# Late norms of a fused transformer kernel: the diagonal scale moves to ScalarE, a table load and a bank wait move back, a branch product is split

## The diff under test

VectorE no longer writes the diagonal of the late norms: it ends with the reciprocal, and ScalarE writes the two blocks, at a place of its own in each stage. The dummy square root comes after the high parts instead of ahead of them. The convolution waits for its gate bank after the two upper products. The last branch product a is done in two halves, with the first branch product b between them.

```diff
                 def up(phase, e, q, turn, i):
                     pe.wait_ge(*before_turn(f"sc_up{q}", turn))
-                    pe.wait_ge(*before_turn(f"sc_gate{q}", turn))
                     for h in range(2):
                         feature(bank(f"sc_up{q}")[:, h * S:(h + 1) * S], phase, e + h, i,
                                 2 if phase == "sc_head" and h == 0 else None)
+                    pe.wait_ge(*before_turn(f"sc_gate{q}", turn))
                     feature(bank(f"sc_gate{q}")[:, 0:S], phase, e + 2, i)
...
-                def branch_a(j):
+                def branch_a(j, halves=range(2)):
-                    pe.wait_ge(*before_turn(f"bra{j}"))
-                    for n in range(2):
+                    if 0 in halves:
+                        pe.wait_ge(*before_turn(f"bra{j}"))
+                    for n in halves:
...
-                    last.then_inc(*fills(f"bra{j}"))
+                    if 1 in halves:
+                        last.then_inc(*fills(f"bra{j}"))
...
-                branch_a(3)
+                branch_a(3, (0,))
                 pe.wait_ge(*read_out("ybT"))
                 branch_b(0)
+                branch_a(3, (1,))
                 branch_b(1)
...
+            def scale_on_diagonal(n):
+                act.wait_ge(ev("inverse_rms"), NTH[n] + 1)
+                for t in range(NT):
+                    ins = A(diag[:, t * P:(t + 1) * P], ident[:], ACT.Copy, scale=stat[:, 6 + t:7 + t])
+                ins.then_inc(ev("diag"), 1)
...
             def norm_late(n, gain, name=None):
+                high(n, gain)
                 A(warm[:], epst[:], ACT.Sqrt)
-                high(n, gain)
                 for t in range(NT):
                     square(t)
...
                 root(0)
-                for e in range(1, 4):
+                follow("l0_index", 1)
+                scale_on_diagonal(0)
+                for e in (2, 3):
                     follow("l0_index", e)
...
                         A(LOW[:, q % 2, k, :], bank(f"{name}_{part}{q % 2}")[:, S:2 * S],
                           ACT.Copy).then_inc(ev(f"{name}_low"), 1)
+                        if phase == f"{name}_head" and k == 0:
+                            scale_on_diagonal(n)
...
                     follow(phase, e + 1, i)
+                    if phase == "sc_head":
+                        scale_on_diagonal(2)
                     follow(phase, e + 2, i)
...
                           ACT.Copy).then_inc(*frees(f"pq{q}"))
+                        if i == q == 0:
+                            scale_on_diagonal(6)
                         follow("peer_q", 2 * q + 1, i)
...
-                chain(V.reciprocal(stat[:, 6:8], stat[:, 4:6]))
-                for t in range(NT):
-                    ins = V.tensor_scalar(diag[:, t * P:(t + 1) * P], ident[:], stat[:, 6 + t:7 + t], None, ALU.mult)
-                ins.then_inc(ev("diag"), 1)
+                V.reciprocal(stat[:, 6:8], stat[:, 4:6]).then_inc(ev("inverse_rms"), 1)
```

## The computation

```python
def _rmsnorm(x, w):
    y = x * lax.rsqrt(jnp.mean(x * x, axis=-1, keepdims=True) + EPS)
    return y * w

x = _parallel_mixer_layer(x, ...)                # norm 0
x = _swiglu_ffn(x, l0_ffn_norm, ...)             # norm 1
x = _short_conv_layer(x, l1_conv_norm, ...)      # norm 2
x = _swiglu_ffn(x, l1_ffn_norm, ...)             # norm 3
x = _rmsnorm(x, final_norm)
...                                              # mixers of the second block
merged = (jax.nn.sigmoid(ga) * (y_a @ w_branch_a)
          + jax.nn.sigmoid(gb) * (y_b @ w_branch_b))
x = x + merged @ w_out
h2 = rms_norm(x, norm2_g)                        # norm 6
x = x + peer_ffn(h2, ...)
```

## Baseline

| what | before |
| --- | --- |
| median of three runs | 1730.31 us (1729.34 to 1732.81) |
| profiled execution, its own time | 1730.61 us |
| span of its profile | 1728.9 us |
| granted TensorE clock, mean | 0.997 |
| TensorE matmul busy | 1691.6 us, 98% |
| ScalarE, VectorE, GpSimd busy | 58%, 59%, 61% |
| the chain of waits: TensorE, GpSimd, VectorE, ScalarE | 77%, 11%, 3%, 3% |
| one diagonal block on VectorE, 10 in all | 1.225 us median (0.614 to 1.398) |
| a ScalarE copy of 128x256 / of 128x512 | 0.37 us / 0.63 us |
| norms 0, 1, 2, 3, 5, 6 start their transposes at | about 6, 207, 397, 495, 684 and 922 us |

### One profiled run, no edit

The page is one execution under the profiler, slowest core; times in us unless marked ns, Lnnn a source line. Parts: engine busy times, 40 slices in busy tenths (PEclk is TensorE's granted clock), DMA queues, the critical chain, the costliest instruction groups (busy, mean ns, idle before and its releaser), DMA issues.

```text
span 1728.9 us, 30571 instructions
## 1 busy us (share of the span) xinstructions
PE 1691.6 (98%) x9862; PEld 1475.5 (85%) x9862; DVE 1026.3 (59%) x2280; ACT 1002.0 (58%) x1971; POOL 1051.3 (61%) x828
## 2 busy tenths in 40 slices
PE   8989999999999999999999999999999999999999
PEld 8777888888988888899988888888999888888887
DVE  3775433224252333654533788867999866666776
ACT  5555655555455556665535766676656655555554
POOL 8445789997989998986637889987666400000000
PEclk9999999999999999999999999999999999999999
DMA  6223455554555555544524555554555555556775
GB/s 236 88 97 110 147 183 185 191 186 156 184 169 184 192 183 182 174 156 134 184 74 147 162 180 193 184 183 160 165 167 167 176 190 191 193 193 221 243 241 169
DMA packets 91853, 299.01 MB, mean 173 GB/s; under 512 B 10208, under 2 KB 22624, under 8 KB 91520
## 3 DMA queue, kind: packets, MB, share of 16 engines
q1 hardware_dynamic: 91152, 293.64, 51.1%
q0 software_dynamic: 480, 4.35, 0.7%
q10 hardware_dynamic: 144, 0.08, 0.0%
HBM read 290.69 MB, written 7.34 MB: 172 GB/s over the span
## 4 chain that ended last, share of the span: by engine, by line
PE 77%; POOL 11%; issue 5%; DVE 3%; ACT 3%; DMA 0%; POOLq 0%; SPq 0%; DVEq 0%; ACTq 0%
PE bank L684 46%; PE bank L716 15%; POOL w_lo L628 11%; PE bank L717 7%; PE bank L1314 3%; PE bank L662 1%; PE bank L1229 1%; ACT w_hi L1360 1%; PE bank L762 1%; PE bank L776 0%; DMA ring<-stream 0%; DVE arena L2119 0%; PE bank L902 0%; PE bank L1239 0%; ACT h_high_and_low L1376 0%
## 5 line engine op out<-in xcount | busy, mean ns | idle before, releaser
L628 POOL TENSOR_TENSOR w_lo<-ring,w_hi 128x512 fp32r<-128x512 f32 x804 | 1043.8, 1307 | 316.4 <-ACT w_hi L1360 276.7
L1360 ACT ACTIVATE w_hi<-ring 128x512 fp32r<-128x512 f32 x1060 | 666.3, 632 | 628.5 <-PE bank L684 362.8
L716 PE MATMUL bank<-h_high_and_low,w_hi 128*128 128x512 f32 x1728 | 617.3, 400 | 0.5 <-POOL w_lo L628 0.5
L717 PE MATMUL bank<-h_high_and_low,w_lo 128*128 128x256 f32 x1728 | 484.6, 280 | 0.0
L716 PEld LDWEIGHTS bank<-h_high_and_low,w_hi 128*128 128x128 f32 x1728 | 324.7, 188 | 78.0 <-POOL w_lo L628 0.8
L717 PEld LDWEIGHTS bank<-h_high_and_low,w_lo 128*128 128x128 f32 x1728 | 326.4, 189 | 1.6
L684 PE MATMUL bank<-h_high_and_low,w_hi 128*128 128x256 f32 x1504 | 286.7, 288 | 13.5 <-DVE arena L2121 5.6
L684 PE MATMUL bank<-w_hi,A_hi 128*128 128x512 f32 x728 | 284.4, 391 | 1.3 <-DVE A_lo L2655 0.7
L684 PE MATMUL bank<-w_lo,A_hi 128*128 128x512 f32 x728 | 283.8, 390 | 0.0
L684 PE MATMUL bank<-w_hi,A_lo 128*128 128x512 f32 x728 | 283.3, 389 | 0.0
L684 PEld LDWEIGHTS bank<-h_high_and_low,w_hi 128*128 128x128 f32 x1504 | 240.1, 193 | 17.8 <-DVE arena L2121 5.7
(11 more groups left out here) (365 smaller groups left out, 1706.9 us busy)
## 6 DMA issues: line engine op xcount, KB each, us to landing
ring<-stream SPq DMA_DIRECT2D x530, 512.0 KB, 3.3
spill<-mask_parts SPq DMA_DIRECT2D x48, 128.0 KB, 1.7
XN<-spill SPq DMA_DIRECT2D x48, 128.0 KB, 3.3
arena<-branch_w POOLq DMA_DIRECT2D x1, 3072.0 KB, 13.1
X<-x SPq DMA_DIRECT2D x2, 512.0 KB, 4.5
arena<-kv_w SPq DMA_DIRECT2D x1, 1024.0 KB, 7.4
out<-X SPq DMA_DIRECT2D x4, 256.0 KB, 2.1
arena<-row POOLq DMA_DIRECT2D x1, 512.0 KB, 4.9
```

The lines of the kernel that those rows point to most:

```text
L628: nc.gpsimd.tensor_tensor(w_lo[:, hs, :], ring[:, slot(phase, e), k * HALF:(k + 1) * HALF], w_hi[:, hs, :].bitcast(F32), ALU.subtract) \
L716: mm(dst[:, 0:2 * S], high, h[:, k, :, :], start=k == 0, stop=False, skip_group_check=True)
L717: last = mm(dst[:, 0:S], low, h_hi[:, k, :], start=False, stop=k == KC - 1, skip_group_check=True)
L1360: A(w_hi[:, half_slot(phase, e, k), :], ring[:, slot(phase, e), k * HALF:(k + 1) * HALF], ACT.Copy).then_inc(rounded, 1)
```

## A guess before measuring

The prediction took TensorE, busy 98% of the span, to bound the kernel. Its terms, 1.85 + 1.5 + 1.2 + 0.5 = about 5 us, took 1730.3 to 1725.3 us, with a range from 1723.3 to 1728.2 us.

## Measured

About level: a run takes 0.44% less time than it did.

The kernel after takes 1721.74 us (median of four executions, 1720.47 to 1725.13), the kernel before 1730.43 us beside it. The ratio is 0.9956, with a 95% interval of 0.9940 to 0.9973: the change saves about 7.6 us, between 4.7 and 10.4. The forecast was 1725.3 us, with a range from 1723.3 to 1728.2, so the kernel came out faster than the whole range.

What follows compares the result with a forecast made beforehand.

Steps and rivals of the forecast that it cites:

- TensorE bounds the kernel, and each idle time at a seam is worth what its row shows: Whole kernel: TensorE busy 98% of the span, matmuls kept; removed seam waits count as shown unless weights then come late.
- 1.85 us for the two FFNs: Spreading of the scale in both FFNs: the waits for the diagonal, 0.94 and 0.92 us, both go.
- ScalarE writes the blocks in about 0.5 us, before TensorE asks: Diagonal in both FFNs: ScalarE writes it in about 0.5 us, against 2.37 us for VectorE's two blocks beside GpSimd.
- The convolution gives 1.5 us: Convolution's start: TensorE's 1.66 us wait should go without table load and gate bank's wait; counted as 1.5 us.
- late weights: Convolution and experts: GpSimd's low parts come late and stall TensorE, say 9 us in all, giving 1734 us; slower had 0.04.
- The table load at the convolution: Convolution's start: ScalarE loads a table for 1.28 us while the transposes are ready; moving it helps remove the 1.66 us wait.
- The output product gives 1.2 us: Output product: its first wait, 1.24 us, goes because the first branch product b ends 1.73 us sooner.
- The experts give 0.5 us of 1.48: Start of the experts: 1.48 us wait behind the table load; only 0.5 us counted, since GpSimd's next low part doesn't move.
- The sum of 5 us: Whole kernel: 1.85 + 1.5 + 1.2 + 0.5 = about 5 us saved, from 1730.3 to 1725.3 us.

## Looking back

### Why the prediction was right or wrong

**The main cause.** The change takes away idle time of TensorE at six places of five seams: both FFNs' wait for the diagonal, two waits in the convolution, one at the output product, one at the experts. In two traces of the whole change, from two measurements, the three stretches that hold them are 7.69 and 7.76 us shorter than in the trace of the kernel before, and the two measurements of the whole kernel gave 7.6 and 6.4 us by their ratios. For the stretch of the two FFNs and the convolution the parts add up in the traces: the wait for the convolution's gate bank, moved alone, gave 2.08 us, the later table load alone 1.12 and the diagonals alone 2.61, together 5.81, and the whole change 5.74. At the start of the experts they don't: 0.49 us less for the table load alone, 0.53 more for the diagonals alone, 0.48 less for the whole.

**TensorE bounds the kernel, and each idle time at a seam is worth what its row shows.** The first half was right: the matmuls stayed, TensorE's busy time moved by 1.4 us only, and time saved at a seam stayed saved. The second half was too low. A row shows the idle time, and the restart comes on top. From the last product before the spreading to the first one behind it the first FFN took 1.68 us before and 0.48 after: 1.20 us for a wait shown as 0.94. For the second FFN it was 1.67 and 0.48. The forecast counted 1.85 us for the two FFNs; the diagonals moved alone gave 2.61 in the stretch, and gave 0.53 back at the experts, a cost that the forecast's sum had at nothing and that the whole change doesn't show.

**ScalarE writes the blocks in about 0.5 us, before TensorE asks.** Right in kind, and 0.69 us in size. That VectorE's blocks are slow because of GpSimd is not shown. All ten ran while GpSimd was at work, and a single one took between 0.61 and 1.40 us; the pair in the first FFN (2.37 us from 214.60) lay inside three GpSimd instructions that ran from 214.36 to 218.12. ScalarE's pair of 0.69 us ran beside GpSimd too (one instruction from 215.07 to 216.37). By the Trainium skill, SBUF — State Buffer, section "Who interferes with whom", VectorE in one of its two-port modes and GpSimd exclude each other from a shared pair of ports for a whole instruction. The times above are consistent with that; no run here takes GpSimd away to show it.

**The convolution gives 1.5 us.** This is the step that failed. It gave 3.28 us: the trace after is 0.54 us ahead of before at the convolution's transposes and 3.82 us ahead at those of the second FFN. Of the 2.6 us by which the sum was short, 1.8 lie here, 0.5 in the two FFNs and 0.3 at the output product. The forecast read the 1.66 us before the first product, took the gate bank's wait for a part of that alone, and took off a little for late weights. The first product alone, measured from the transposes, came 1.80 us sooner, 0.3 more than counted. But the same wait stood in the helper `up`, which queues one chunk's products, for every chunk. At the second chunk it asked for the bank that held the spread scale, before two products that didn't need it, and TensorE stood 1.18 us behind the spreading, 1.42 with its restart (1.91 us from product to product before, 0.49 after). With the wait moved alone this idle time was gone; with everything changed except this wait, it was back at 1.18 us and the stretch was 2.03 us longer. The feared late weights did not come here: no wait for GpSimd stands in the convolution after.

**The table load at the convolution.** Right: moved alone it cut the first wait from 1.66 to 0.42 us, by its 1.28 us nearly whole. By the Trainium skill, ScalarE: Activation LUTs, section "What ACT_TABLE_LOAD costs", a load takes about 1283 ns and a drain of about 1380 ns comes with it. The trace agrees with the load, 1.28 us. It doesn't show the drain as lost time: the load began at 397.64, the engine's last rounding had ended at 397.62, and the next activation started at 398.93. Here the measurement decides: the moved load took 1.24 us from the wait and 1.12 us from the whole stretch of FFNs and convolution.

**The output product gives 1.2 us.** Right in kind, a little low: 1.47 us in the whole change and 1.46 with the split alone.

**The experts give 0.5 us of 1.48.** Right for the whole change: 0.48 us. The forecast held that GpSimd's next low part is bound to squares and roundings that don't move. In before it started 6.36 us after the second half of the transposes, in after 6.55, and TensorE waits 0.64 us for it there.

**The sum of 5 us.** With the second wait of the convolution, and all waits with their restarts, it is 7.7 us. That puts the kernel at 1722.7 us, and 1721.74 was measured. The remaining microsecond is well inside the interval of the measurement (4.7 to 10.4 us saved); the seams don't explain it, and no run shows it to be more than the luck of the executions.

**What stays open.** Each part alone left the median of ten executions within 2.5 us of before, and the later table load alone was even measured 2.45 us slower, although its trace is 1.6 us shorter at the seams. The whole change with only the convolution's gate bank's wait put back was measured 0.46 us faster than the whole change, not slower. Added up, the four medians come to 2.6 us more than before; the whole, on other occasions, to 6.8 and 8.7 us less. The traces show where such amounts come and go, in stretches where the change takes nothing away: the start with the first mixer had between 169.9 and 173.9 us (the first norm's diagonal moved there too, but two kernels that leave it alone had 172.2 and 172.4), the final norm with the start of the second mixer 116.0 in two traces and 117.3 to 117.6 in six, the experts' stage 422.4 to 422.6 or 426.4. The first two go with the granted clock: from 80 to 110 us it was 0.83 in the four traces with the shorter start (up to 171.9 us) and 0.77 in the other four (from 172.2), and from 780 to 810 us it was 1.00 in the two short ones and 0.94 in the six. What picks these levels, and whether a part of the change tips one, was not settled. So the gains of the parts are shown in the traces, one execution each, and not in the medians; that of the whole is shown in both.

### What to carry to other kernels

Where a bank or buffer is asked for in a helper that runs per chunk, read the rows of every chunk near the seam, not only the first: one wait placed ahead of work that doesn't need it can cost twice, and the second time it names another releaser. Price a wait by the distance from the last useful matmul to the next one, against the same distance where nothing waits; here that was 0.2 to 0.3 us more than the idle time in the row. And compare two traces by windows cut at the same instructions, before a difference of medians is put down to an edit: a stretch that nobody touched, the experts, moved by 4 us, more than any part of this change.

### What the runs showed of the hardware

**One loop, two paces at full clock.** In the first half of the experts' stage the same loop ran at one of two paces. The windows of TensorE with before first (228 matmuls in 40 us), then of before with only the diagonals moved to ScalarE (233):

```profile
1020.00:1060.00 40.00, 40.00 (x228) 1.00 0.54 177
```

```profile
1020.00:1060.00 40.00, 40.00 (x233) 1.00 0.55 180
```

The granted clock is 1.00 in both. The distance from a pair of products to the next was 0.353 us in one and 0.347 in the other, for about the first 210 us of the stage, and that alone makes the 3.9 us between 426.4 and 422.5; behind it both ran alike. Four of the eight traces had each pace, the whole change one in each of its two. What sets it is not known from these runs.

**The granted clock fell behind light work, in some traces.** In the second mixer 24 products of two columns each are followed by products of 256 columns. The windows of TensorE right behind them, before and then after:

```profile
792.60:800.00 7.40, 7.40 (x64) 1.00 0.37 108
```

```profile
787.60:795.00 7.40, 7.40 (x51) 0.77 0.20 73
```

With the same instructions ahead of it the clock stayed at its upper level of 2.4 GHz in the first trace and was at the lower one, 1.2 GHz, for about 3 us in the second: from 788.46 to 791.02 three products took 0.64 us, against 0.36 us in before. That is the 1.5 us that the final norm with the start of the second mixer took longer (117.55 against 116.04). The kernel with only the gate bank's wait moved reached the stage at the same time as before to 0.02 us (761.98 against 761.96) and took 1.5 us longer over it, so the time since the start doesn't decide it.
